# Joining x and the latent weights into one slab per chunk, with fewer warm-up matmuls and fewer early pw1 slabs, in a two-layer decoder trunk

**Profiler page.** The page is one execution under the profiler, slowest core; times in us unless marked ns, Lnnn a source line. Parts: engine busy times, 40 slices in busy tenths (PEclk is TensorE's granted clock), DMA queues, the critical chain, the costliest instruction groups (busy, mean ns, idle before and its releaser), DMA issues.

```text
span 461.9 us, 6354 instructions; the slowest of 8 cores (455.7 to 461.9 us)
## 1 busy us (share of the span) xinstructions
PE 345.9 (75%) x2303; PEld 132.8 (29%) x2303; DVE 246.4 (53%) x675; ACT 140.9 (31%) x392; POOL 115.8 (25%) x184
## 2 busy tenths in 40 slices
PE   7999988978768667666576667789957777666764
PEld 5433543554212111110110111268635311110110
DVE  0633562480794586356744334439559696754343
ACT  2152461382342124111421111243653332231111
POOL 2201000043235232323233231007405243233200
PEclk9998887767766555555555555779987666555555
DMA  7999999959999999999999999999995999999994
GB/s 191 328 328 330 332 339 315 334 176 284 340 332 339 337 337 340 331 331 329 329 344 336 338 331 338 329 328 335 307 338 190 291 339 337 338 338 343 336 339 164
DMA packets 27552, 146.00 MB, mean 316 GB/s; under 512 B 3200, under 2 KB 3584, under 8 KB 15360
## 3 DMA queue, kind: packets, MB, share of 16 engines
q0 software_dynamic: 13840, 99.62, 64.2%
q1 hardware_dynamic: 13536, 45.95, 30.6%
q10 hardware_dynamic: 144, 0.02, 0.0%
HBM read 145.44 MB, written 0.13 MB: 315 GB/s over the span
## 4 chain that ended last, share of the span: by engine, by line
DMA 42%; PE 31%; DVE 15%; ACT 7%; issue 4%; POOL 0%; DVEq 0%; POOLq 0%; ACTq 0%
DMA sb_arena<-uv,sb_idx 42%; PE wide L569 11%; DVE sb_junk L1378 6%; PE bank L698 4%; PE bank L766 2%; PE bank L768 1%; PE wide L547 1%; PE wide L681 1%; PE bank L783 1%; ACT sb_wv L1098 1%; PE wide L596 1%; PE wide L822 1%; PE bank L822 1%; PE bank L547 1%; PE bank L630 1%
## 5 line engine op out<-in xcount | busy, mean ns | idle before, releaser
L1378 DVE SCALAR_TENSOR_TENSOR sb_junk<-wide,sb_arena 128x1024 bf16<-128x1024 f32 x94 | 115.1, 1224 | 131.7 <-DMA sb_arena<-uv,sb_idx 101.0
L698 PE MATMUL bank<-sb_arena,sb_wv 128*32 128x256 f32 x752 | 97.6, 611 | 86.0 <-ACT sb_wv L1098 85.5
L511 POOL DMA_INDIRECT sb_arena<-uv,sb_idx x94 | 91.1, 969 | 255.9 <-PE bank L698 163.8
L681 PE MATMUL wide<-sb_stack,sb_sel 96*128 96x512 bf16 x188 | 92.4, 595 | 0.0
L1091 ACT ACTIVATE sb_acts<-sb_dots 128x1 f32<-128x1 f32 x94 | 19.0, 202 | 193.7 <-DVE sb_junk L1378 193.6
L698 PEld LDWEIGHTS bank<-sb_arena,sb_wv 128*32 128x32 f32 x752 | 18.5, 137 | 164.7 <-ACT sb_wv L1098 163.1
L569 PE MATMUL wide<-sb_ring,sb_h_win 128*32 128x128 f32 (+2 forms) x640 | 50.2, 356 | 6.1 <-ACT sb_stack L1024 4.7
L569 PEld LDWEIGHTS wide<-sb_ring,sb_h_win 128*64 128x64 f32 (+1 forms) x640 | 36.5, 152 | 15.8 <-ACT sb_stack L1024 5.2
L681 PEld LDWEIGHTS wide<-sb_stack,sb_sel 96*128 96x128 bf16 x188 | 13.1, 112 | 66.1 <-issue 65.2
L1098 ACT ACTIVATE sb_wv<-sb_gate_w,sb_acts 128x4 f32<-128x4 f32 x94 | 27.9, 297 | 3.0
L396 POOL TENSOR_TENSOR sb_arena<-sb_arena,sb_consts 128x992 f32<-128x992 f32 x4 | 8.6, 2158 | 35.6 <-DVEq L1631 35.6
(11 more groups left out here) (270 smaller groups left out, 371.3 us busy)
## 6 DMA issues: line engine op xcount, KB each, us to landing
sb_ring<-w_q SPq DMA_DIRECT2D x32, 512.0 KB, 18.8
sb_ring<-pw SPq DMA_DIRECT2D x22, 512.0 KB, 12.6
sb_ring<-w_in SPq DMA_DIRECT2D x8, 512.0 KB, 16.5
sb_ring<-w_out SPq DMA_DIRECT2D x8, 512.0 KB, 20.6
sb_ring<-w_in SPq DMA_DIRECT2D x8, 336.0 KB, 8.6
sb_arena<-uv,sb_idx POOLq DMA_INDIRECT x94, 21.3
sb_ring<-mla_w_uq SPq DMA_DIRECT2D x3, 384.0 KB, 17.0
sb_ring<-mla_w_ukv SPq DMA_DIRECT2D x2, 512.0 KB, 18.0
```

Source lines behind the costliest of these rows:

```text
L511: pool.indirect_dma_start(uv[n % UV][:, :], None, t[f"uv{layer}"], bass.IndirectOffsetOnAxis(ap=idx[:, sg, q:q + 1], axis=0)).then_inc(S(f ...
L681: a = pe.matmul(wide[n % 2][:, cols], sel[:, col * P:(col + 1) * P], stack[which][:, cols], start=True, stop=True)
L698: a = pe.matmul(bank[half][tile * GROUP:(tile + 1) * GROUP, 0:width], wv[:, n % WV, at:at + GROUP], uv[n % UV][:, D + width * tile:D + wid ...
L1378: dve.scalar_tensor_tensor(out=junk[:, :], in0=wide[n % 2][:, :], scalar=1.0, in1=uv[n % UV][:, 0:D], op0=ALU.mult, op1=ALU.mult, accum_ou ...
```

**Old kernel.**

| | us |
|---|---|
| time before, median of 3 runs | 464.52 (463.63 to 465.11) |
| profiled execution, its time | 463.77 |
| its span on the slowest core | 461.9 |
| spans of the 8 cores | 455.7 to 461.9 |
| TensorE busy | 345.9 (75%) |
| VectorE busy | 246.4 (53%) |
| ScalarE busy | 140.9 (31%) |
| GpSimd busy | 115.8 (25%) |
| DMA | 146.00 MB, mean 316 GB/s |

**Computes.**

```python
for layer in range(2):
    h = rms_norm(x, ...)
    if layer == 0:
        z = h @ w_in                      # 1024 x 1696: u 512, v 512, q_lat 384, kv_lat 256, k_pe 32
        ...                               # a: gMLP gating of u, v; b: latent attention of the rest
        x = x + concat(a, b) @ w_out
    else:
        z = h @ w_pw1 + b_pw1             # 1024 x 2048
        a, g = split(z); z = depthwise_conv31(a * sigmoid(g))
        x = x + silu(rms_norm(z)) @ w_pw2 + b_pw2
    h = rms_norm(x, ffn_norm[layer])
    # PEER: queries h @ w_q (1024 x 2048), scores against two sets of 128 keys per head,
    # 16 best of 16384 experts for each of 8 heads; rows expert_u[idx], expert_v[idx] are gathered
    x = x + sum(gelu(expert_u[idx] . h) * gate * expert_v[idx])
```

**Change tried.** Three things. For each of the 8 chunks, x (256 columns) and the latent weights (672 columns) are laid side by side on the host and come as one contiguous slab of 928 columns; x stays in its ring slot, so that slot 0 is written again only when x has been squared and copied. The gated part of w_in is a contiguous tensor of its own. The attention's `prob`, which had shared x's memory, gets its own place. Warm-up calls: 3 instead of 8. Slabs of pw1 that SyncE issues early: 8 instead of 10; GpSimd's two follow them, and six, not four, come last.

```diff
-PW1_EARLY = 10
+PW1_EARLY = 8
...
-    for name, count, width in (("w_in_lat", KC, LAT), ("w_in_gm", GM_FIRST, 2 * GH * GD), ("w_uq", QCH, MH * QK),
+    for name, count, width in (("x_lat", KC, SEQ + LAT), ("w_in_gm", GM_FIRST, 2 * GH * GD), ("w_uq", QCH, MH * QK),
...
-        x_all = part(KC, SEQ)
+        prob = part(MH // 2, SEQ)
...
-            if name == "w_in_lat":
-                return t["w_in"][0, k * P:(k + 1) * P, 2 * GH * GD:INW]
             if name in ("w_in_gm", "w_in_gm2"):
-                k += GM_FIRST if name == "w_in_gm2" else 0
-                return t["w_in"][0, k * P:(k + 1) * P, 0:2 * GH * GD]
+                return t["w_in_gm"][k + (GM_FIRST if name == "w_in_gm2" else 0)]
...
+        def x_slabs(k, to):
+            n = first["x_lat"]
+            return ring[:, n + k:n + to, 0:SEQ]
...
         def _(sp):
+                if n == RING:
+                    sp.wait_ge(S("x_sq"), len(X_CUTS) - 1)
+                    sp.wait_ge(S("x_kept"), 1)
                 if n >= RING:
                     sp.wait_ge(S("slab_used"), n - RING + 1)
...
-                if n in X_CUTS[:-1]:
-                    to = X_CUTS[X_CUTS.index(n) + 1]
-                    sp.dma_start(x_all[:, n:to, :], t["xT"][:, n:to, :]).then_inc(S(f"in_x{n}"), 16)
...
         def _(pool):
-            for c in X_CUTS[:-1]:
-                pool.wait_ge(S(f"in_x{c}"), 16)
-            pool.tensor_copy(x_win[:, :, 0:WIN], x_all[:, :, 0:WIN])
+            for k in range(KC):
+                pool.wait_ge(S(f"slab_landed{first['x_lat'] + k}"), 16)
+            x = x_slabs(0, KC)
+            pool.tensor_copy(x_win[:, :, 0:WIN], x[:, :, 0:WIN])
...
         def _(pe):
             pe.wait_ge(S("c_ones"), 1)
-            keep_warm(pe, 8, 7)
+            keep_warm(pe, 3, 7)
             for k in range(KC):
                 pe.wait_ge(S("h0"), k + 1)
-                slab_ready(pe, first["w_in_lat"] + k)
+                slab_ready(pe, first["x_lat"] + k)
+                w = slab("x_lat", k)[:, SEQ:]
...
         def _(act):
             for c, to in zip(X_CUTS, X_CUTS[1:]):
-                act.wait_ge(S(f"in_x{c}"), 16)
-                act.activation(sq_all[:, c:to, :], x_all[:, c:to, :], ACT.Square).then_inc(S("x_sq"), 1)
+                for k in range(c, to):
+                    act.wait_ge(S(f"slab_landed{first['x_lat'] + k}"), 16)
+                act.activation(sq_all[:, c:to, :], x_slabs(c, to), ACT.Square).then_inc(S("x_sq"), 1)
...
         # VectorE
             for i, c in enumerate(X_CUTS[:-1]):
-                dve.wait_ge(S(f"in_x{c}"), 16)
                 for k in range(c, X_CUTS[i + 1]):
-                    dve.tensor_scalar(h_all[:, k, :], x_all[:, k, :], norm_gain[:, 0, k:k + 1], None, ALU.mult).then_inc(S("h0"), 1)
+                    dve.wait_ge(S(f"slab_landed{first['x_lat'] + k}"), 16)
+                    dve.tensor_scalar(h_all[:, k, :], x_slabs(k, k + 1)[:, 0, :], norm_gain[:, 0, k:k + 1], None, ALU.mult).then_inc(S("h0"), 1)
...
-            dve.wait_ge(S("x_kept"), 1)
...
         # host
+        x_lat = _np.concatenate([x[order].T.reshape(KC, P, SEQ), a["w_in"][0, :, 2 * GH * GD:].reshape(KC, P, LAT)], axis=2)
```

More of the change, by code:

```diff
@@ L267, in build @@
         ql_tok = part(QRANK)
-        prob = x_all.rearrange("p a b -> p (a b)")[:, 0:MH // 2 * SEQ].rearrange("p (h k) -> p h k", k=SEQ)
         kT = sq_all.rearrange("p a b -> p (a b)")[:, 0:MH * SEQ].rearrange("p (h k) -> p h k", k=SEQ)
@@ L418, in _ @@
                     continue
-                if n in X_CUTS[:-1]:
-                    to = X_CUTS[X_CUTS.index(n) + 1]
-                    sp.dma_start(x_all[:, n:to, :], t["xT"][:, n:to, :]).then_inc(S(f"in_x{n}"), 16)
                 sp.dma_start(ring[:, n % RING, 0:width], slab_src(name, k)).then_inc(S(f"slab_landed{n % RING}"), 16)
-                if n == first["w_in_lat"] + KC - 1:
+                if n == first["x_lat"] + KC - 1:
                     sp.dma_start(consts[:, :], t["consts"]).then_inc(S("in_const"), 16)
@@ L458, in _ @@
             f.then_inc(S("c_freq"), 1)
-            for c in X_CUTS[:-1]:
-                pool.wait_ge(S(f"in_x{c}"), 16)
-            pool.tensor_copy(x_win[:, :, 0:WIN], x_all[:, :, 0:WIN])
-            pool.tensor_copy(x_win[:, :, WIN:SLOT], x_all[:, :, PAIR_AT:WIN]).then_inc(S("x_kept"), 1)
+            for k in range(KC):
+                pool.wait_ge(S(f"slab_landed{first['x_lat'] + k}"), 16)
+            x = x_slabs(0, KC)
+            pool.tensor_copy(x_win[:, :, 0:WIN], x[:, :, 0:WIN])
+            pool.tensor_copy(x_win[:, :, WIN:SLOT], x[:, :, PAIR_AT:WIN]).then_inc(S("x_kept"), 1)
             pool.iota(iota16[:, :], pattern=[[1, TOPK]], base=0, channel_multiplier=0,
@@ L759, in _ @@
             pe.wait_ge(S("c_ones"), 1)
-            keep_warm(pe, 8, 7)
+            keep_warm(pe, 3, 7)
             for k in range(KC):
                 pe.wait_ge(S("h0"), k + 1)
-                slab_ready(pe, first["w_in_lat"] + k)
+                slab_ready(pe, first["x_lat"] + k)
+                w = slab("x_lat", k)[:, SEQ:]
                 for blk in range(NBLK):
-                    pe.matmul(bank[blk][:, 0:KVRANK + ROPE], h_all[:, k, blk * P:(blk + 1) * P], slab("w_in_lat", k)[:, QRANK:LAT],
+                    pe.matmul(bank[blk][:, 0:KVRANK + ROPE], h_all[:, k, blk * P:(blk + 1) * P], w[:, QRANK:LAT],
                               start=k == 0, stop=k == KC - 1)
-                pe.matmul(bank[2][0:SLOT, 0:QRANK], h_all[:, k, 0:SLOT], slab("w_in_lat", k)[:, 0:QRANK],
+                pe.matmul(bank[2][0:SLOT, 0:QRANK], h_all[:, k, 0:SLOT], w[:, 0:QRANK],
                           start=k == 0, stop=k == KC - 1).then_inc(S("slab_used"), 1)
@@ L1120, in _ @@
             act.wait_ge(S("x_r"), 1)
-            act.wait_ge(S("slab_used"), last_of("w_in_lat"))
+            act.wait_ge(S("slab_used"), last_of("x_lat"))
             for blk in range(NBLK):
@@ L1677 @@
     shared = {
-        "w_in": a["w_in"], "mla_w_uq": a["mla_w_uq"], "mla_w_ukv": a["mla_w_ukv"],
+        "w_in_gm": a["w_in"][0, :, 0:2 * GH * GD].reshape(KC, P, 2 * GH * GD), "mla_w_uq": a["mla_w_uq"], "mla_w_ukv": a["mla_w_ukv"],
         "w_out": w_out, "pw1": pw1, "pw2": blocks(a["conv_w_pw2"][0], "pw2"),
@@ L1748 @@
         pos[:, NBLK] = positions[both]
-        xt = x[order].T.reshape(KC, P, SEQ).transpose(1, 0, 2)
-        own = {"gains": gains, "consts": consts, "gm_w": w, "pos": pos, "xT": xt}
+        x_lat = _np.concatenate([x[order].T.reshape(KC, P, SEQ), a["w_in"][0, :, 2 * GH * GD:].reshape(KC, P, LAT)], axis=2)
+        own = {"gains": gains, "consts": consts, "gm_w": w, "pos": pos, "x_lat": x_lat}
         ins.append({**shared, **{k: _np.ascontiguousarray(v) for k, v in own.items()}})
```

**Estimate beforehand.** TensorE was taken to bound the kernel up to the first gather, then the DMA engines to layer 0's end and again in layer 1. 464.5 - 1.5 + 1.0, pw1 slabs 0, gave 464.0 us, range 461.8 to 466.0.

**After the run.** Faster: a run takes 1.1% less time than it did.

The changed kernel takes 459.43 us, median of 13 runs (457.47 to 463.00), against 464.52 us for the kernel before in the same comparison (13 runs): a ratio of 0.9892, 95% interval 0.9863 to 0.9920. It is faster by 1.1%, about 5 us.

What follows compares the result with a forecast made beforehand.

Steps and rivals of the forecast that it cites:

- the two pw1 slabs leave a time in which DMA pauses anyway, so they count 0: Before the first gathers: 1 MB, about 3.2 us at 324 GB/s, leaves 98 to 100 us (DMA share 0.03); counted 0.
- the slabs come back before a pause that has room: At 350 to 355 us, DMA share 0.27: the two moved pw1 slabs fit in before this pause; counted 0.
- The feared case: Strongest slower case: TensorE slow for 6 us after its gap, w_q1 2 us late in the convolution; 467.4 us.
- the start saves 1.5 us, slow products give back 1.0, and the net 0.5 is carried to the first gather: Kernel start: first matmul at 7.3 instead of 8.75 us, first chunks slowed by 0.4 for some 2.5 us; net -0.5 us.
- that saving reaches the end whole: From the first gather to the kernel's end: the 0.5 us saved at the start stays whole, 464.5 to 464.0 us.
- TensorE is slow after a short warm-up and a gap: First chunks, after three warm-up calls and a 2 us gap: products may run slowed by 0.4, giving back 1.0 us.
- A rival that fell: the granted clock: Rival from the experiments: earlier start and higher granted clock bring the first index forward, giving all the gain; no chance given.

**Why the prediction was wrong: transfers ahead of the gathers were counted as free.**

The forecast was 464.0 us, a change of -0.5; the measured one is -5.1.

**The main cause of the outcome.** In the kernel before, the DMA engines are full on every core from about 8 us to 92 us (share 0.97 to 1.02), just before the first gathers, and again from 100 us until the gathers of layer 0 are nearly done (0.97 to 1.00 up to 290 us). Two parts of the change give them to the gathers sooner. Sending two pw1 slabs (1 MB) behind the gathers instead of ahead of them, and nothing else, took the kernel from 459.50 to 457.73 us (ratio 0.9962, 0.9947 to 0.9978). Joined x and latent weights, with the contiguous w_in, and nothing else, took it to 458.10 us (0.9974, 0.9959 to 0.9990). The shorter warm-up alone gave 459.08 us (0.9998, 0.9984 to 1.0012), nothing. Together that is 0.66%, of the 1.1% to be explained. Two comparisons of the whole change gave more, 1.08% and 0.94%, on chips where the kernel before takes 464.5 and 463.0 us; one on a chip where it takes 459.8 gave 0.61%. On that last chip, putting the two slabs back ahead of the gathers within the whole change cost 0.6 us (+-0.9) of the time, though 1.8 us (+-0.4) of the mean span of the cores. What makes the kernel before slower on some chips, why the change takes more off there, and whether the parts help each other, is open. In the two comparisons with profiles of both kernels the mean first index came 2.5 and 2.2 us sooner, of 4.5 and 5.0 us at the end of layer 0; the shorter warm-up gave 0.3 and 0.9 us there on another chip, and how much of the gain rests on the rest of it is not shown.

**Step: the two pw1 slabs leave a time in which DMA pauses anyway, so they count 0.** This step failed. It rested on the page's core, the slowest, which has a DMA share of 0.03 at 98 to 100 us. That core reached its first index at 97.7 us. The others did at 90.5 to 97.1, and six of them had a share of 0.97 to 1.03 at 92 to 96 us; five of these were still at 0.96 to 1.04 at 96 to 100. There the two slabs stood in front of the gathers. Moved, they are worth 1.5 us (+-0.4) of the mean span alone, and 1.8 (+-0.4) within the whole change. It is less than the 3.2 us that 1 MB takes, and with eight slabs a pause does appear before the gathers: share 0.28 to 0.42 on six cores at 92 to 96 us.

**Step: the slabs come back before a pause that has room.** This held. In the kernel before, at 345 to 350 us, six of eight cores had a share of 0.30 to 0.45, and after the change the shares are 0.75 to 1.03; the time from the end of layer 0 to the first index of layer 1 stayed, 46.4 and 46.1 us. The feared case, in which the weights behind them come 2 us late, did not occur.

**Step: the start saves 1.5 us, slow products give back 1.0, and the net 0.5 is carried to the first gather.** This came out nearly as said, with larger terms. With three warm-up calls alone the mean first product starts at 6.15 us, against 8.40 with eight calls on the same chip. That is 2.25 us sooner: the data was there for a first product at 5.55 to 6.65 us, where it was forecast to land at about 7.0. At 22 us 0.39 is left of it, and at the first index 0.33 (91.48 and 91.81 us).

**Step: that saving reaches the end whole.** For three calls alone the time and the mean span don't move (-0.0 us, +-0.4), which is too coarse to tell where 0.3 us went. With joined slabs and ten early pw1 slabs, three calls for eight made the mean first index 0.9 us sooner (90.84 against 91.78) and the end of layer 0 no sooner (295.82 and 295.69), so there the saving was lost in the gathers; it is one profile of each. In the kernel before, the two cores that came 4.5 us late to the first index ended layer 0 2.8 us behind the others. So the step is too simple while the DMA engines are full, but it was a small term and not the miss.

**Step: TensorE is slow after a short warm-up and a gap.** This held. On core 1 after the change the first four products took 2.29 us after three calls, starting at 6.70 us; after eight calls they took 1.13 in the kernel before, about half as long. Part of what the start saved went there. The granted clock of the profile shows 1.00 in that stretch on the same core, so the slowness is in the instructions' durations; on core 7 the granted clock itself is 0.77 from 10 to 15 us. The ratio of the two is near that of the clock's two levels, 1.2 and 2.4 GHz. The Trainium skill, "TensorE: Matmul & The Clock Gate", Part 1, says that an array which has been idle runs at 1.2 GHz until it has been busy for a while; by that rule, the trace agrees, 2.29 against 1.13 us.

**What the prediction left out: the joined slab makes the stream itself better.** It took the bytes and their rate as unchanged, and so put this part of the change at nothing beyond the start. In the kernel before, from 10 to 20 us, one core of a pair moves 242 to 272 GB/s and its neighbour 326 to 343 (on the chip where it takes 463 us); with joined slabs all move 300 to 315. By 40 us a core has moved 0.35 to 0.5 MB more, 1.1 to 1.5 us of the DMA engines' time, and the measured gain is 0.9 us (+-0.4) of the mean span. The contiguous w_in alone brought 0.3 us (+-0.3), ratio 0.9995 (0.9983 to 1.0006), so what is left is x in five transfers with rows of 1 KB, and the latent weights, which are now one row of 3.7 KB together. That is argued by subtraction, between two chips, and how they cost time was not isolated: rows, number of transfers and the order of issue changed at once. The uneven halves are not shown to be the cost: between runs of one chip the sum of a pair at 10 to 20 us was 595 to 600 GB/s without joined slabs and 603 to 627 with them, and three quarters of the added bytes come before and after that stretch. The Trainium skill, "HBM Reference", Specifications (TRN2), says that the two cores of a domain share its bandwidth; the uneven halves of the pairs fit that, with 334 and 271 GB/s on cores 0 and 1.

**A rival that fell: the granted clock.** Two cores of the first profile of the kernel before had 0.81 from 40 to 70 us and came 4.5 us late to their first index, and none after the change did. It looks like the whole gain. But a second profile of the kernel before had 1.00 on all cores from 40 to 60 us and still took 463.07 us; its mean end of layer 0, 300.2 us, is only 0.7 us sooner than in the first (300.9).

**What to carry to other kernels.**

Before a prefetch is called free, look at the DMA share of every core in the stretch where the next transfers start, not of the slowest one alone: here the slowest core was the latest one, whose engines had had the most time to run dry. Where the share is near 1 at that moment, bytes ahead cost time (here 1.5 to 1.8 us of the mean span for 1 MB), and an earlier start of the compute chain need not pay; move bytes to a pause, or make the stream run better. And follow a saving at the start for some steps before counting it: here 2.25 us at the first product were 0.39 at 22 us. Judge small changes by the mean span of the cores as well as by the slowest one, and on more than one chip.

**What was not expected of the hardware.**

- The same kernel, before the change, took 459.5, 459.8 and 463.0 us on the three chips of the experiments, and 464.5 us in the first comparison; the whole change was worth 0.61% where it took 459.8 and 0.94% where it took 463.0.
- Separate x and weight transfers at the start split a pair of cores unevenly, 271 and 334 GB/s, at DMA shares of 0.98 and 1.01: a busy share near 1 doesn't say how much the engines move. The sum of the pair, 605 GB/s, was near the 615 of joined slabs.
- Moving 1 MB out of the way gained 1.8 us (+-0.4) on the mean core and 0.6 us (+-0.9) on the slowest, in the same runs.
